# Output weights of the last tile in the place of keys, and a replanned order of the instructions

**Trace summary.** The page is one execution under the profiler, slowest core; times in us unless marked ns, Lnnn a source line. Parts: engine busy times, 40 slices in busy tenths (PEclk is TensorE's granted clock), DMA queues, the critical chain, the costliest instruction groups (busy, mean ns, idle before and its releaser), DMA issues.

```text
span 1279.6 us, 27617 instructions; the slowest of 8 cores (1271.7 to 1279.6 us)
## 1 busy us (share of the span) xinstructions
PE 1208.7 (94%) x9399; PEld 656.9 (51%) x9575; DVE 705.5 (55%) x1936; ACT 789.0 (62%) x1290; POOL 229.2 (18%) x335
## 2 busy tenths in 40 slices
PE   5998899999999999999989999999999999999997
PEld 2445455444544555555555555555555555555543
DVE  3568686564865357544565445663337644345644
ACT  4787877355644466555766557766667657676722
POOL 1334141000221012210112101221002121011200
PEclk9999999999999999999999999999999999999999
DMA  8787889563978346643555334754329534122463
GB/s 245 232 258 196 208 252 252 191 210 126 282 202 260 149 148 175 223 132 120 161 144 201 120 116 150 168 206 112 133 81 237 151 126 142 67 100 79 146 214 117
DMA packets 123089, 218.54 MB, mean 171 GB/s; under 512 B 73792, under 2 KB 82496, under 8 KB 109376
## 3 DMA queue, kind: packets, MB, share of 16 engines
q1 hardware_dynamic: 122944, 216.68, 56.1%
HBM read 167.89 MB, written 32.51 MB: 157 GB/s over the span
## 4 chain that ended last, share of the span: by engine, by line
PE 85%; DMA 5%; DVE 4%; issue 3%; ACT 2%; SPq 1%; POOL 0%; DVEq 0%; POOLq 0%; ACTq 0%
PE ps_pg L530 57%; PE ps_acc L530 15%; PE ps_qk L954 8%; PE ps_qk L530 3%; DMA sb_KT<-w_in 1%; DMA sb_khat<-sb_ktT 1%; DMA sb_wbuf<-wsc 1%; DMA sb_KT<-w_up_a 1%; DMA sb_hT<-sb_hb 0%; PE ps_pg L877 0%; PE ps_pg L763 0%; DVE sb_tmp L1099 0%; DMA sb_KT<-w_out 0%; DVE sb_gatedB L911 0%; ACT sb_PT L962 0%
## 5 line engine op out<-in xcount | busy, mean ns | idle before, releaser
L962 ACT ACTIVATE sb_PT<-ps_qk 128x1024 bf16<-128x1024 f32 (+2 forms) x445 | 412.0, 968 | 127.5 <-PE ps_qk L954 124.7
L530 PE MATMUL ps_pg<-sb_hT,sb_wbuf 128*128 128x512 bf16 x1468 | 399.4, 379 | 7.6 <-issue 1.6
L530 PE MATMUL ps_acc<-sb_V,sb_PT 128*128 128x129 bf16 x3340 | 376.3, 220 | 6.9 <-DVE sb_oaf L1001 2.9
L530 PEld LDWEIGHTS ps_acc<-sb_V,sb_PT 128*128 128x128 bf16 x3340 | 263.7, 98 | 124.6 <-issue 17.3
L530 PE MATMUL ps_pg<-sb_wbuf,sb_hT 128*128 128x512 bf16 x821 | 211.4, 383 | 9.3 <-DVE sb_szB L737 1.4
L530 PEld LDWEIGHTS ps_pg<-sb_hT,sb_wbuf 128*128 128x128 bf16 x1536 | 142.5, 98 | 132.2 <-issue 21.0
L1064 DVE SCALAR_TENSOR_TENSOR sb_tmp<-sb_tmp,ps_pg 128x512 f32<-128x512 f32 x112 | 76.7, 686 | 181.5 <-PE ps_acc L530 133.7
L1049 ACT ACTIVATE sb_tmp<-ps_pg 128x512 f32<-128x512 f32 x128 | 76.4, 598 | 120.7 <-PE ps_pg L530 70.3
L954 PE MATMUL ps_qk<-sb_QT,sb_KT 64*128 64x256 bf16 (+1 forms) x1754 | 129.1, 267 | 1.4 <-ACT sb_PT L962 0.5
L1013 POOL TENSOR_TENSOR sb_statE<-sb_statE,sb_mhalf 128x1 f32<-128x1 f32 x128 | 75.6, 595 | 274.7 <-DVE sb_statE L1011 266.1
L530 PEld LDWEIGHTS ps_pg<-sb_wbuf,sb_hT 128*128 128x128 bf16 x864 | 79.7, 98 | 87.7 <-issue 19.0
(11 more groups left out here) (175 smaller groups left out, 1358.0 us busy)
## 6 DMA issues: line engine op xcount, KB each, us to landing
sb_wbuf<-wsc SPq DMA_DIRECT2D x90, 1024.0 KB, 5.7
sb_KT<-w_in SPq DMA_DIRECT2D x112, 256.0 KB, 5.7
sb_xr<-x SPq DMA_DIRECT2D x34, 512.0 KB, 5.5
sb_xa<-x SPq DMA_DIRECT2D x30, 512.0 KB, 7.0
out<-sb_xr SPq DMA_DIRECT2D x30, 512.0 KB, 4.6
wsc<-sb_wbuf SPq DMA_DIRECT2D x13, 1024.0 KB, 8.8
sb_KT<-w_out SPq DMA_DIRECT2D x16, 256.0 KB, 6.1
wsc<-sb_yT SPq DMA_DIRECT2D x2, 1024.0 KB, 6.4
```

The lines of the kernel that those rows point to most:

```text
L530: return P.op(_pe(n), lambda e: e.matmul(out=out_f(), lhsT=lf(), rhs=rf(), start=start, stop=stop, **kw), reads=reads, writes=writes, mode ...
L962: P.op({"act": (0.075 + (hi - lo) / 600.0, 0.1)}, lambda e, c=c, lo=lo, hi=hi: e.activation(out=PT[pt.i][:, :, lo:hi], in_=qk[:, 2 * half: ...
```

**Timings so far.**

- time, median of 3: 1287.65 us (1287.59 to 1288.79)
- profiled execution: its time, its span: 1283.19 us, 1279.6 us
- spans of the 8 cores: 1271.7 to 1279.6 us
- TensorE busy: 1208.7 us, 94% of the span
- VectorE, ScalarE, GpSimd busy: 705.5, 789.0, 229.2 us
- DMA queue q1: 216.68 MB, 56.1% of 16 engines
- chain that ended last: PE 85%, DMA 5%, DVE 4%, issue 3%, ACT 2%

**Task.**

```python
def hybrid_layer(x, ...):                       # one batch element: 4096 rows of 1024
    h = rms_norm(x, g_pre)
    qa, ka, va, za, qb, kb, vb, zb, lr, gate_a, gate_b = split(h @ w_in)
    # A: differential attention, causal, with ALiBi slopes 2**-2, 2**-4, 2**-6, 2**-8 of four heads
    oa = diff_attention(qa, ka, va, lam, slopes)
    ya = (rms_norm(oa, g_sub_a) * (1 - lam_init) * silu(za)) @ w_up_a
    # B: gated linear attention; the decay comes from lr, the state runs over the sequence
    glog = log_sigmoid(lr @ w_alpha + b_alpha) / 16
    ob = gla_chunked(qb, kb, vb, glog)
    yb = (rms_norm(ob, g_sub_b) * silu(zb)) @ w_up_b
    y = sigmoid(gate_a) * ya + sigmoid(gate_b) * yb
    return x + rms_norm(y @ w_out, g_post)
```

**Modification.** The two 1 MB chunks of the output weights (W_O) of tile 7 are loaded into KT[:, 0, :] and KT[:, 1, :], the keys of heads 0 and 1, once no instruction reads those any more, and not into the ring of weight buffers. The other edits change constants of the plan: the pace of tile 0's and tile 1's attention, decay ("g") and linear attention ("c"), of the same two in later tiles, of stage_a of tile 2 ("a"), and of write-backs of four weight chunks (WB, indices 3 to 6: W_ZA, W_QK, W_VB, W_ZB). The planner's cost for a PE instruction after a DMA goes from 0.11 to 2.51 us, that for a DMA after a computation from 0.64 to 0.9, and the extra cost of 0.42 us on VectorE, where either engine could take an operation, ends at prio 0.75 and no longer at 2.07.

```diff
--- before.py
+++ after.py
@@ -32,8 +32,8 @@
 UNDERFLOW = 104.0
 REACH = [min(S, math.ceil((2.0 * math.sqrt(NORM_Q * NORM_K) + UNDERFLOW) / s / 128.0 + 127.0 / 128.0) - 1) for s in SLOPES]
 
-PACE = {"att": ((-0.14, 0.98), (0.86, 1.93)), "c": ((0.29, 0.74), (1.53, 2.08)),
-        "g": ((-0.19, 0.01), (0.85, 1.05)), "b": ((-1, -0.4), (-0.23, 0.17)), "a": ((-2, -1), (-0.55, -0.45), (1.17, 1.62))}
+PACE = {"att": ((-0.15, 0.97), (0.86, 1.93)), "c": ((0.42, 0.93), (1.53, 1.75)),
+        "g": ((-0.2, 0.0), (0.85, 1.05)), "b": ((-1, -0.4), (-0.23, 0.21)), "a": ((-2, -1), (-0.55, -0.45), (1.32, 1.77))}
 
 ENGS = ("pe", "act", "dve", "pool", "sp")
 SEM_LAT = 0.15
@@ -196,7 +196,7 @@
                     st = o.ready if o.ready > ef else ef
                     if best is not None and st > best[0]:
                         continue
-                    if len(o.alts) > 1 and any(max(o.ready, free[a]) + o.alts[a][0] + (0.42 if a == "dve" and o.prio < 2.07 else 0.0) < st + o.alts[e][0] + (0.42 if e == "dve" and o.prio < 2.07 else 0.0) for a in o.alts):
+                    if len(o.alts) > 1 and any(max(o.ready, free[a]) + o.alts[a][0] + (0.42 if a == "dve" and o.prio < 0.75 else 0.0) < st + o.alts[e][0] + (0.42 if e == "dve" and o.prio < 0.75 else 0.0) for a in o.alts):
                         continue
                     ok = True
                     new = {}
@@ -267,9 +267,9 @@
                         if d.eng == "pe" and "pe" in s.alts:
                             t = d.start
                         elif "pe" in s.alts:
-                            t = d.fin + (0.11 if d.is_dma else 0.11)
+                            t = d.fin + (2.51 if d.is_dma else 0.12)
                         else:
-                            t = d.fin + SEM_LAT + (1.0 if d.is_dma and "sp" not in s.alts else 0.64 if "sp" in s.alts and not d.is_dma else 0.0)
+                            t = d.fin + SEM_LAT + ((1.02 if s.prio > -0.4 else 0.24) if d.is_dma and "sp" not in s.alts else 0.9 if "sp" in s.alts and not d.is_dma else 0.0)
                         r = max(r, t)
                     s.ready = r
                     for a in s.alts:
@@ -481,7 +481,7 @@
         def program(sparse):
             P = _Prog()
             for nm, n in (("pg", NPG), ("w", NW), ("xa", 2), ("xr", 2), ("hb", 2), ("tmp", NTMP), ("PT", NPT), ("oaf", NO), ("otmp", 2),
-                          ("pge", 6), ("pgl", 4), ("statA", NST), ("statF", NST), ("statB", NST), ("statE", NST), ("stg", NSTG - 4), ("gatedB", 2)):
+                          ("pge", 6), ("pgl", 4), ("wl", 2), ("statA", NST), ("statF", NST), ("statB", NST), ("statE", NST), ("stg", NSTG - 4), ("gatedB", 2)):
                 P.pool(nm, n, nm not in ("pg", "tmp", "pgl"), {"w": NWX, "xa": 2, "hb": 4, "stg": 4}.get(nm, 0))
 
             def hx(t):
@@ -604,7 +604,7 @@
 
             converted, opened = set(), set()
             OPENING = (W_VA, W_QA, W_KA)
-            WB = [0.49] * 3 + [1.03] * 4 + [2.2] * 8
+            WB = [0.07] * 3 + [1.36] * 4 + [2.2] * 8
 
             def piece(w, k, c, src, rearr, scale, skey, opened_before):
                 b = P.buf("stg")
@@ -819,7 +819,7 @@
                     b = P.buf("pg")
                     tm(w, t, s, b, after=[f"vb{s}"])
                     copy(lambda s=s: vb[:, s, :], lambda b=b: pg[b.i][:], [b], [f"vb{s}"], 512)
-                P.at(*PACE["g"][t] if t < 2 else (t + 0.3, t + 0.5), "g")
+                P.at(*PACE["g"][t] if t < 2 else (t + 0.17, t + 0.37), "g")
                 if sparse:
                     squares(t)
                 decay(t)
@@ -862,7 +862,7 @@
                     silu(w, t, s, szB, "szB")
 
             def stage_gla(t):
-                P.at(*PACE["c"][t] if t < 2 else (t + 0.49, t + 1), "c")
+                P.at(*PACE["c"][t] if t < 2 else (t + 0.44, t + 1), "c")
                 for s in range(4):
                     sl = slice(s * 128, (s + 1) * 128)
                     bA = P.buf("pg")
@@ -1067,7 +1067,16 @@
                      reads=tg, writes=[f"yT{yx(t)}_{j}"] + (["ytdone"] if t == 0 and j == 0 else ["stgearly"] if t == 1 and j == 0 else []))
 
             def stage_f(ts):
-                wo = [acquire(W_O), acquire(W_O + 1)]
+                def last(n):
+                    w = P.buf("wl")
+                    P.op({"sp": (0.42, 0.0)}, lambda e: e.dma_start(out=KT[:, w.i, :], in_=wsc[W_O + n]), reads=[f"wsc{W_O + n}"],
+                         writes=[(w, k) for k in range(8)] + [f"KT{x}_{c}" for x in range(2) for c in range(8)], dma=lambda: f"wll{w.i}", nbytes=1 << 20)
+                    return w
+
+                def wv(w):
+                    return KT[:, w.i, :] if w.pool == "wl" else wbuf[w.i][:, :]
+
+                wo = [last(0), last(1)] if ts[-1] == NT - 1 else [acquire(W_O), acquire(W_O + 1)]
                 for t, s in [(t, s) for t in ts for s in range(4)]:
                     g = 4 * t + s
                     xb, st = P.buf("xa" if t == NT - 1 and s >= 2 else "xr"), P.buf("statF")
@@ -1080,14 +1089,14 @@
                     if both:
                         for hh, kc in [(hh, kc) for hh in range(2) for kc in range(7)] + [(0, 7), (1, 7)]:
                             mm(lambda b=bs[hh]: pv(b), lambda kc=kc, s=s, t=t: yv(t, kc)[:, s * 128:(s + 1) * 128],
-                               lambda kc=kc, hh=hh: wbuf[wo[hh].i][:, kc * 512:(kc + 1) * 512], kc == 0, kc == 7, 512,
+                               lambda kc=kc, hh=hh: wv(wo[hh])[:, kc * 512:(kc + 1) * 512], kc == 0, kc == 7, 512,
                                [f"yT{yx(t)}_{kc}", (wo[hh], kc)], [bs[hh]] + (["qk0", "qk1"] if kc == 0 else []), claim=zs + [st] if hh == kc == 0 else ())
                     for hh in range(2):
                         b, z = bs[hh], zs[hh]
                         if not both:
                             group(b, 8, [f"yT{yx(t)}_{kc}" for kc in range(8)] + wk(wo[hh]),
                                   lambda kc, s=s, t=t: yv(t, kc)[:, s * 128:(s + 1) * 128],
-                                  lambda kc, hh=hh: wbuf[wo[hh].i][:, kc * 512:(kc + 1) * 512], claim=zs + [st] if hh == 0 else [])
+                                  lambda kc, hh=hh: wv(wo[hh])[:, kc * 512:(kc + 1) * 512], claim=zs + [st] if hh == 0 else [])
                         P.op({"act": (0.571, 0.02)}, lambda e, b=b, z=z, st=st, hh=hh: e.activation(out=tmp[z.i][:], in_=pv(b), func=AF.Square,
                                                                                                      scale=1.0 / math.sqrt(D), accum_out=statF[st.i][:, hh:hh + 1]),
                              reads=[b], writes=[(st, hh), z])
```

**Forecast.** TensorE was taken to bound the kernel nearly everywhere, with only its 71 us of idle time to win. 1287.65 - 1.4 (end) - 1.5 (second pass) gave about 1284.7 us, range 1280.0 to 1290.0.

**Outcome.** Run time went down by 0.96%.

The kernel takes 1274.95 us (1273.93 to 1275.03) where the kernel before took 1287.62 (1286.47 to 1288.79): ratio 0.9904, 95% interval 0.9888 to 0.9921. A fourth execution took 1454.62 us with a lower granted clock (0.83 to 0.85) on four cores; it, and executions like it, are left out of the range, the ratio and all that follows, though the median still counts it. The forecast was 1284.7 with a range from 1280.0; the gain is four times as large.

What follows compares the result with a forecast made beforehand.

Steps and rivals of the forecast that it cites:

- The end: Output projection of the last tile: its wait for a weight chunk goes once the chunks take the keys' place, minus 1.4 us.
- the other wait for a chunk: Near 1221 us, 1.2 us: ring buffers held by tile 6's output projection, DMA engines full; unchanged by the move, counted as nothing.
- The second pass: Between 120 and 140 us, TensorE idle 4.3 of 20 us: replanning closes a third of these holes, minus 1.5 us.
- The later tiles: Tiles after the early replanning, with small scattered TensorE waits: nothing gained on balance.
- The rival: Tile 2's later x rows and moved write-backs meet full DMA engines from 140 us: new 4.3 us wait, 1290.5 us; slower 0.20.

**Why the prediction was right in direction and wrong in size.**

The main cause of the measured 12.7 us is in the planner's cost of a DMA that feeds TensorE, together with the place of linear attention in the pass. Two edits, 2.51 instead of 0.11 us from a DMA to a TensorE instruction that needs it, and earlier paces of decay (0.17 instead of 0.3 of a pass) and linear attention (0.44 instead of 0.49) in tiles 2 to 7, gave a ratio of 0.9921 when they were put into the old kernel together; moving the last output weights alone gave 0.9986. The product is 0.9907 and the whole change 0.9904. The DMA cost is the part that can't be left out: with it set back to 0.12 us and all else new, the ratio was 0.9988 (0.9957 to 1.0019).

- **The end.** The forecast took off 1.4 us for the wait for a weight chunk. Right: with the placement alone the wait was gone and the kernel 1.8 us faster (0.9986, 0.9972 to 1.0000), and with everything new but this the 1.4 us wait came back. The forecast left the other wait for a chunk, 1.2 us near 1221 us, untouched ("the move changes neither"), and counted nothing for it. It went as well: with the placement alone it stood on three of eight cores instead of six, 0.3 us a core instead of 0.7, and with the new order and the old placement on none. TensorE's loss, the time between the starts of its matmuls beyond what their columns need, fell after 1200 us from 5.1 to 2.1 us a core, 1.7 to 2.4 of it by the placement.
- **The second pass.** The forecast had a third of its holes close, for 1.5 us. In the windows one sees something like that: 4.3 us of idle time became 3.3 and the granted clock stayed at 1.00 instead of falling to 0.83. But the kernels have to be compared at equal work, that is, when the same sum of matmul time has been started. So compared, the 2 us won there at 177 us were lost again by 272 us, and the new kernel was 1.3 us late at 618 us. With the early paces, the write-backs and the copy rule set back, the ratio was 0.9899 (0.9848 to 0.9950) instead of 0.9904. No run shows this term; that run alone would not exclude 1.5 us, the equal work speaks against it. The 71 us of idle time that the forecast started from were too many by missing records of the page: cores with all records show 52 to 57.
- **The later tiles.** That they give "nothing on balance", because their waits are small and scattered, is the step that failed. By equal work, 8.0 us were won in the passes of tiles 4 to 7, from 618 to 1220 us (median of six cores). The waits were small (at most 2.1 us each behind 560 us) but not all scattered. The largest group stood before the state matmuls of linear attention, of each tile the first, which need keys that a DMA transposes. The planner's model let such a transpose land 2.6 us after its issue; it took 2.5 to 7.6 us, 5.3 in the median of the core shown, and TensorE came to the matmuls 5.4 to 6.9 us after the issue (tiles 2 to 7, medians of six cores). In the new kernel it came after 6.6 to 9.7, and the waits for the keys fell from 3.4 to 0.2 us a core. They are part of the gain and not all of it. From 560 to 1200 us, TensorE's whole loss fell by 5.8 us a core, of which 3.2 lay at these matmuls; there the waits for the keys fell by 2.4 us and those for three results of VectorE, beside attention, by 3.9, while 2.5 us of others appeared. The slowest core of the old kernel's profile waited 2.6 us for the keys, the six others compared 0.7 to 5.7 us.
- **The rival.** New TensorE waits of 4.3 us from x rows and write-backs did not come. But a constant nearer to the measured one can lose: with the 2.51 us alone the waits for the transposed keys were gone (3.4 to 0.2 us a core) and the kernel was slower, 1.0025 (1.0004 to 1.0046). By equal work this loss had arisen by 372 us, where that kernel was 5.7 us late; why is not known. With decay and linear attention earlier in the pass as well it was 0.9921, where the two alone (1.0025 and 0.9954) multiply to 0.9979. That the earlier pace makes room for the matmuls that are pushed back fits the traces, in which the waits for those three results of VectorE are gone with both edits, but is argued and not shown.

What stays open: the 2.51 us hold for every DMA that TensorE needs, weights and transposed rows too, and no run confines them to the transposed keys; so how much of the gain is the keys' is read from the waits alone. With the old paces but all else new the ratio was 0.9933, better than the 2.51 us and the placement would give by themselves (1.0011). So some of the other constants seem to stand in for the paces; one of them, the 0.9 us to a DMA after a computation, was set back in the new kernel and changed nothing (0.9902). Which one, and whether it is more than a lucky order, the runs don't say.

**What to carry to other kernels.**

When a program orders its own instructions by a cost model, compare the model's time for each kind of transfer with the time from issue to landing in the trace, and read the median and the spread over cores and executions, not the best case. A list of waits of one core is not enough for this: one core waited 0.7 us and another 5.7 in the same execution. Test such a constant together with the paces beside it: the one alone lost 0.25%, both won 0.8%. And compare two orders by equal work, not by equal times: a hole that closes in one window may only have moved.

**What the runs showed of the hardware.**

- A DMA transpose of 128 KB between tiles on the chip took 2.5 to 7.6 us from issue to landing, 5.3 in the median, in the same kernel on the same core, with the DMA engines 45% busy on average.
- With the same order of instructions on all four compute engines, the waits for these transposes were 3.4 us a core in one execution and 5.4 in another (the chips may differ), and within one execution 0.7 to 5.7 us from core to core.
- In the kernel before, TensorE's granted clock fell to its lower level (1.2 GHz) for 3.4 us in mid-run on four of the six cores compared, on two of them at 125 to 132 us, about the idle stretch of the second pass; after, on one of six.
- The page's busy time of TensorE on the core shown before was low by 176 missing records; the weight loads, complete at 9575, give it away. It showed 71 us of idle time where cores with all records showed 52 to 57.
